# The down projection of a SwiGLU feed-forward as seven-product blocks in the gate/up pipeline

### What does this kernel compute?

```
def merge_and_ffn(x, attn_o, gla_o, gr, gate_a, gate_b, gla_on_g, w_oa, w_ob, w_o,
                  norm2_g, w_gu, w_down):
    ...
    x = x + merged @ w_o
    hn = rms_norm(x, norm2_g)
    gt, up = jnp.split(hn @ w_gu, 2, axis=-1)
    return x + (jax.nn.silu(gt) * up) @ w_down
```

### Which lines change?

The down weights now go through the block pipeline as well. A part of n gate/up blocks is followed by four down blocks, each for two output tiles of 128 features; its two weight halves are the two halves of the part's rows, so a product takes n/2 k-steps. The parts become 6, 8, 8, which are 11 k-steps over a layer. Gate/up tiles are ordered so that tiles of the two halves alternate, and each pair makes the seven operands of the down products: three are the plain results, four are differences (P5, P7, P6, P4 below), each with a high and a low part. The operands take the space of the panel weights, so the next layer's first three panels are loaded only in the last down block, and its norm splits from the third tile on run beside the next layer's first two panels. The output tiles of the last layer are transposed and stored beside the down blocks, the last two after the last block.

```diff
-FF_PARTS = (8, 8, 6)
+FF_PARTS = (6, 8, 8)
...
-    first = 0
-    for part, n in enumerate(FF_PARTS):
-        for m in range(KD):
-            out.append(("down", (part, m), [("w_ffn_down", first * P, n, m * P, P, 0)]))
-        first += n
...
+def ff_blocks():
+
+    out, first = [], 0
+    for part, n in enumerate(FF_PARTS):
+        out += [("gu", part, s, first + s % 2 * (n // 2) + s // 2) for s in range(n)]
+        out += [("dn", part, j, 2 * j) for j in range(KD // 2)]
+        first += n
+    return out
...
+    order = [("P1", 0), ("P5", 0), ("P2", 0)]
+    for i in range(N_BLOCK):
+        follows, first_down = i + 1 < N_BLOCK, i - 1 in LAST_GU
+        order += [("P6", i)] if i not in LAST_GU else []
+        order += [("P2", i)] if first_down else []
+        order.append(("P3", i))
+        if i in LAST_GU:
+            order += [("P7", i), ("P4", i), ("P1", i + 1), ("P5", i + 1)]
+            continue
+        order += [("P1", i + 1)] if follows else []
+        order.append(("P7", i))
+        order += [("P2", i + 1), ("P5", i + 1)] if follows else []
+        order += [("P6", i + 1)] if i + 1 in LAST_GU else []
+        order.append(("P4", i))
...
+MID_HIGHS = ("P1", "P5", "P3", "P7", "P6", "P2", "P4")
+MID_SUMS = ("P5", "P7", "P6", "P4")
+MID_DVE = ("P1", "P3", "P2")
...
+            self.add("fup", i)
+            if kind == "gu" and at % 2:
+                self.add("mid_sum", "P7", i)
+                self.add("mid_sum", "P6", i)
+            if n < N_BLOCK and not last_gu:
+                self.product("P5", n)
+                if n == N_BLOCK - 1 and self.layer < DEPTH - 1:
+                    self.add("wload", base + N_LAYER + 1)
+                    self.add("wload", base + N_LAYER + 2)
+            self.low_sum("P6", n)
+            if kind == "gu" and at % 2:
+                self.add("mid_low", "P3", i)
...
+            self.add("fmid", i)
+            if kind == "gu":
+                self.add("mid_sum", "P4" if at % 2 else "P5", i)
+            if last_gu:
+                self.add("mid_low", "P2", i)
+                self.ff_sums(n, ("S3",))
+            if ff_last_part(i) and self.layer < DEPTH - 1 and at in (1, 2):
+                self.layer += 1
+                self.close_down(at - 1)
+                self.layer -= 1
+            if i == N_BLOCK - 2 and self.layer < DEPTH - 1:
+                self.weights(base + N_LAYER)
...
+        if self.layer == DEPTH - 1:
+            self.y(KD - 2)
+            self.y(KD - 1)
...
+                if self.layer and p < base + 2 and i % 2 == 0 and left:
+                    self.close_down(left.pop(0))
...
+                    if kind == "wload":
+                        last = "P1" if step[1] % N_LAYER == 0 else "P5"
+                        e.wait_ge(ff_done, ff_no(last, N_BLOCK - 1) + 1)
+                        load_panel(step[1])
...
+                    for k in range(ff_k(b)):
+                        if kind_b == "dn":
+                            hi, lo = (x[:, k, :] for x in mid_ops[FF_PARTS[part], name])
+                            if at_b == 0:
+                                e.wait_ge(*mid_lo_no(name, sum(FF_PARTS[:part]) // 2 + k))
...
+                    elif kind == "mid_sum":
+                        _, name, i = step
+                        hi, lo = mid_op(name, i)
+                        e.wait_ge(mid_hi_done, mid_hi_no(name, i))
+                        e.tensor_tensor(lo, MID_AT[name], hi.bitcast(F32), ALU.subtract).then_inc(mid_lo_too, 1)
...
+                def add_x(b, side):
+
+                    _, part, _, m = FF_BLOCKS[b]
+                    m += side
+                    e.tensor_tensor(halves(x_t[:, m, :]), ff_x, halves(x_t[:, m, :]), ALU.add).then_inc(x_added, 1)
+                    e.wait_ge(x_added, nth(KD + part * KD + m + 1, X_ADDS))
...
                         e.tensor_tensor(ff_x, ff_x, halves(rstd[:]), ALU.mult).then_inc(ff_gate_in, 1)
+                        if FF_BLOCKS[b][0] == "dn":
+                            e.wait_ge(ff_gate_in, ff_block(b) + 1)
+                            add_x(b, 0)
...
+                        if not gu:
+                            add_x(b, 1)
...
+                    elif kind == "mid_sum":
+                        _, name, i = step
+                        x, y = {"P5": ("half1", "half0"), "P7": ("half1_odd", "half1"), "P6": ("half1_odd", "P5"),
+                                "P4": ("half0", "P6")}[name]
+                        e.tensor_tensor(MID_AT[name], MID_AT[x], MID_AT[y], ALU.subtract).then_inc(mid_summed, 1)
+                        e.wait_ge(mid_summed, mid_sum_no(name, i))
```

More of the change, by code:

```diff
@@ L213, with ff_last_part, ff_k @@
 GAIN_LOADS = 3
-def ff_products():
[L218 to L227, removed]
+def ff_blocks():
[5 more added lines that the diff above has]
+    return out
+FF_BLOCKS = ff_blocks()
+N_BLOCK = len(FF_BLOCKS)
+LAST_GU = tuple(i for i in range(N_BLOCK - 1) if FF_BLOCKS[i][0] == "gu" and FF_BLOCKS[i + 1][0] == "dn")
+PAIR_OF = {i: n // 2 for n, i in enumerate(i for i in range(N_BLOCK) if FF_BLOCKS[i][0] == "gu")}
+N_PAIR = FF_TILES // 2
+def ff_last_part(i):
+    return FF_BLOCKS[i][0] == "dn" and FF_BLOCKS[i][1] == len(FF_PARTS) - 1
+def ff_k(i):
+    return 4 if FF_BLOCKS[i][0] == "gu" else FF_PARTS[FF_BLOCKS[i][1]] // 2
+def ff_products():
+    order = [("P1", 0), ("P5", 0), ("P2", 0)]
[12 more added lines that the diff above has]
+        order.append(("P4", i))
     return order
@@ L233 @@
 FF_COPIED = [x for x in FF_ORDER if x[0] in ("P1", "P5", "P6", "P7")]
-FF_SUMS = [(s, b) for b in range(FF_TILES) for s in ("S1", "S2", "S4", "S3")]
+FF_SUMS = [(s, b) for b in range(N_BLOCK) for s in ("S1", "S2", "S4", "S3")]
 FF_SUM_OF = {"P5": "S1", "P6": "S2", "P7": "S3", "P3": "S4"}
@@ L302, in start @@
             self.open(("rs", kind), 0 if kind == "rgv" else 3)
-        self.weights(p + 1)
+        if (p + 1) % N_LAYER:
+            self.weights(p + 1)
         self.add("panel", p)
@@ L399, in prepare @@
         self.add("fprep", name, b)
-        if name == "P4" and b + 3 < FF_TILES:
+        if name == "P4" and b + 3 < N_BLOCK:
             self.add("fload", "up", b + 3)
@@ L405, in ff_sums, with ffn @@
     def ff_sums(self, b, sums):
-        if b < FF_TILES:
+        if b < N_BLOCK:
             for s in sums:
                 self.add("fsum", s, b)
[L410 to L428, removed]
+            if "S3" in sums and b >= 1 and b + 2 < N_BLOCK:
+                self.add("fload", "gate", b + 2)
+    def ffn(self, base):
+        self.product("P1", 0)
+        self.product("P5", 0)
+        self.product("P2", 0)
+        for i in range(N_BLOCK):
+            kind, part, at, _ = FF_BLOCKS[i]
+            last_gu, first_down, n = i in LAST_GU, i - 1 in LAST_GU, i + 1
+            if not last_gu:
+                self.product("P6", i)
+            if first_down:
+                self.product("P2", i)
+            if i and ff_last_part(i - 1) and self.layer == DEPTH - 1:
+                self.y(2 * (at - 1))
+            self.ff_sums(n, ("S1",))
+            if i:
+                self.add("flow", i - 1)
+            self.ff_sums(n, ("S2", "S4") if last_gu else ("S2",))
+            self.product("P3", i)
+            if i == 0:
                 self.rstd(2)
@@ L431, in ff_part @@
                 self.open(("fX", 1), 3, 0)
[L432 to L458, removed]
+            self.add("fgate", i)
@@ new lines, in ffn @@
+            if n < N_BLOCK and not last_gu:
+                self.product("P1", n)
+                if n == N_BLOCK - 1 and self.layer < DEPTH - 1:
+                    self.add("wload", base + N_LAYER)
+            if kind == "gu":
+                self.n_gated += 1
+                self.gate_tmp(("gate", i), "gate_used", self.n_gated)
+                self.add("fsigmoid", i)
+            if i and ff_last_part(i - 1) and self.layer == DEPTH - 1:
+                self.y(2 * at - 1)
+            self.low_sum("P5", n)
@@ new lines, in ffn @@
+            if not last_gu:
+                self.ff_sums(n, ("S4", "S3"))
+            self.product("P7", i)
+            if kind == "gu":
+                self.add("fgated", i)
+            if n < N_BLOCK and not last_gu:
+                self.product("P2", n)
+            self.add("fup", i)
+            if kind == "gu" and at % 2:
+                self.add("mid_sum", "P7", i)
+                self.add("mid_sum", "P6", i)
+            if n < N_BLOCK and not last_gu:
+                self.product("P5", n)
+                if n == N_BLOCK - 1 and self.layer < DEPTH - 1:
+                    self.add("wload", base + N_LAYER + 1)
+                    self.add("wload", base + N_LAYER + 2)
@@ new lines, in ffn @@
+            self.low_sum("P6", n)
+            if kind == "gu" and at % 2:
+                self.add("mid_low", "P3", i)
+            if n in LAST_GU:
+                self.product("P6", n)
+            self.product("P4", i)
+            if last_gu:
+                self.product("P1", n)
```

(150 more changed lines are left out.)

133 lines of the change are left out of this document (65 added, 68 removed).

### What does the profiler show before the change?

The page is one execution under the profiler, slowest core; times in us unless marked ns, Lnnn a source line. Parts: engine busy times, 40 slices in busy tenths (PEclk is TensorE's granted clock), DMA queues, the critical chain, the costliest instruction groups (busy, mean ns, idle before and its releaser), DMA issues.

```text
span 1794.7 us, 33304 instructions
## 1 busy us (share of the span) xinstructions
PE 1733.5 (97%) x12738; PEld 1626.0 (91%) x12738; DVE 1092.1 (61%) x2137; ACT 799.0 (45%) x1544; POOL 782.9 (44%) x510
## 2 busy tenths in 40 slices
PE   7998999999999999999999999999999999999998
PEld 6885997889999999999988869978899999999998
DVE  2858685464687547537537677835647773574463
ACT  5443214564466336426434322336645652462352
POOL 2323451523447446446333334425234563563452
PEclk9999999999999999999999999999999999999999
DMA  4232234214323423413222222441323233234112
GB/s 157 69 88 70 71 84 120 71 37 130 95 65 95 113 59 95 121 40 89 63 74 75 65 72 76 106 117 48 93 85 94 72 95 106 60 95 115 55 52 80
DMA packets 263303, 151.06 MB, mean 84 GB/s; under 512 B 15910, under 2 KB 255594, under 8 KB 263146
## 3 DMA queue, kind: packets, MB, share of 16 engines
q1 hardware_dynamic: 262968, 148.86, 29.9%
q10 hardware_dynamic: 178, 0.07, 0.0%
HBM read 141.53 MB, written 7.37 MB: 83 GB/s over the span
## 4 chain that ended last, share of the span: by engine, by line
PE 81%; DVE 11%; ACT 4%; issue 3%; DMA 1%; SPq 0%; POOL 0%; ACTq 0%; DVEq 0%
PE prod L1480 38%; PE prod L1536 8%; PE prod L1537 8%; PE prod L1538 8%; PE prod L1424 2%; PE prod L1425 2%; PE prod L1426 2%; PE aux L1893 1%; PE aux L1881 1%; PE aux L1856 1%; ACT w_hi L2032 1%; DVE aux L2657 1%; PE aux L1654 1%; PE aux L1829 1%; PE aux L1811 1%
## 5 line engine op out<-in xcount | busy, mean ns | idle before, releaser
L1917 POOL TENSOR_TENSOR w_lo<-w_raw,w_hi 128x1024 fp32r<-128x1024 f32 (+2 forms) x160 | 369.2, 2307 | 719.9 <-ACT w_hi L2032 707.3
L2032 ACT ACTIVATE w_hi<-w_raw 128x1024 fp32r<-128x1024 f32 (+2 forms) x159 | 162.0, 1019 | 271.3 <-PE prod L1480 244.5
L1480 PE MATMUL prod<-in_hi,w_hi 128*128 128x288 f32 x1024 | 233.8, 310 | 6.9 <-DVE in_lo L2411 3.1
L1480 PE MATMUL prod<-in_hi,w_lo 128*128 128x288 f32 x1024 | 220.1, 297 | 0.0
L1480 PE MATMUL prod<-in_lo,w_hi 128*128 128x288 f32 x1024 | 219.8, 296 | 0.0
L1480 PE MATMUL prod<-mid_hi,w_hi 128*128 128x288 f32 x960 | 207.6, 298 | 2.5 <-DVE mid_lo L2411 2.5
L1536 PE MATMUL prod<-t_hi,ff_hi 128*128 128x288 f32 x704 | 208.6, 296 | 1.2 <-ACT in_sum L2086 0.6
L1537 PE MATMUL prod<-t_lo,ff_hi 128*128 128x288 f32 x704 | 207.9, 295 | 0.0
L1538 PE MATMUL prod<-t_hi,ff_lo 128*128 128x288 f32 x704 | 207.1, 294 | 0.0
L1480 PE MATMUL prod<-mid_lo,w_hi 128*128 128x288 f32 x960 | 206.3, 296 | 0.0
L1480 PE MATMUL prod<-mid_hi,w_lo 128*128 128x288 f32 x960 | 206.3, 296 | 0.0
(11 more groups left out here) (334 smaller groups left out, 3785.3 us busy)
## 6 DMA issues: line engine op xcount, KB each, us to landing
w_raw<-in_w_in SPq DMA_DIRECT2D x72, 512.0 KB, 3.9
ff_gate<-in_w_ffn_gu SPq DMA_DIRECT2D x44, 512.0 KB, 5.2
ff_up<-in_w_ffn_gu SPq DMA_DIRECT2D x44, 512.0 KB, 4.0
w_raw<-in_w_ffn_down SPq DMA_DIRECT2D x32, 512.0 KB, 3.8
w_raw<-in_w_o SPq DMA_DIRECT2D x16, 512.0 KB, 3.8
w_raw<-in_w_ffn_down SPq DMA_DIRECT2D x16, 384.0 KB, 3.3
k_pages<-in_cache_k SPq DMA_DIRECT2D x32, 128.0 KB, 2.1
v_pages<-in_cache_v SPq DMA_DIRECT2D x32, 128.0 KB, 2.0
```

The source lines that it names most:

```text
L1480: ins = e.matmul(slot(g)[:, h, :], w[:, slot_w, i * P:(i + 1) * P], a[:, i, h * HALF:(h + 1) * HALF], start=first, stop=last)
L1917: e.tensor_tensor(w_lo[:, p % 2, 0:n], w_raw[:, p % RAW_RING, 0:n], w_hi[:, p % 2, 0:n].bitcast(F32), ALU.subtract).then_inc(w_lo_done, 1)
L2032: e.activation(w_hi[:, p % 2, 0:n], w_raw[:, p % RAW_RING, 0:n], ACT.Copy).then_inc(w_hi_done, 1)
```

### How fast was the old version?

| | |
|---|---|
| time, median of 3 runs | 1795.66 us (1794.69 to 1796.27) |
| span of the profiled execution | 1794.7 us |
| TensorE matmul busy | 1733.5 us, 97% |
| VectorE busy | 1092.1 us, 61% |
| ScalarE busy | 799.0 us, 45% |
| GpSimd busy | 782.9 us, 44% |
| DMA | 151.06 MB, mean 84 GB/s |

### Did it help?

The edit cost 3.5% of the run time.

The changed kernel took 1858.52 us (median of 5, 1858.04 to 1859.03) against 1796.26 us of the kernel before beside it: 1.035 of its time, 95% interval 1.0338 to 1.0362, so 62 us slower where 24 us faster was forecast.

What follows compares the result with a forecast made beforehand. The prediction took TensorE to set the time where the change acts: 1795.7 - 34.8 + 8 + 5 + 2 + 1.5 = 1777 us. Since part of the waits would overlap with slack, it put the likeliest at 1772 us, range 1760 to 1786.

Steps and rivals of the forecast that it cites:

- The saving in products: Down projection: 2112 matmuls in both layers become 1848; the 264 that go, at 0.132 us, save 34.8 us.
- the price of VectorE's new work: Pair of gate/up blocks: 7 x 0.47 - 2 x 0.76 = 1.8 us in 22 us, VectorE near 88%, mostly taken by slack.
- The 5 us added for queueing: Part changes and odd blocks: queueing was to add 5 us.
- The 8 us added: Six-tile part's down blocks: 8.3 us of products fail to hide VectorE's work by about 1 us in 8 blocks.
- The way to a slower end that was named: VectorE limits all 68 blocks, each 0.7 us past its products, with a late first panel: about 1810 us; slower 0.05.
- The 2 us added for the later start of the next layer: Between layers: the next layer's weights and splits start later, adding 2 us.
- The 1.5 us at the end: End of the kernel: the last pair of output tiles closes together behind the last add, adding 1.5 us.

Runs made afterwards that it cites:

- run 152: Not a kernel or experiment: "run" is a verb here, for stretches without waits that make 152 to 154 products in 20 us.

### Why was the prediction wrong?

The main cause: VectorE instructions that read both operands from SBUF waited for GpSimd instructions that read SBUF. With GpSimd's subtractions in the feed-forward blocks replaced by fills, which only write (the low parts they made are then left out), the changed kernel took 1781.14 us instead of 1858.52, by the ratios to the kernel before 76 us less, with VectorE's program untouched. The same replacement in the kernel before gave 1794.18 against 1796.20 us (ratio 0.9982 to 1.0001), nothing clear of the spread. The Trainium skill, "SBUF — State Buffer", section "Who interferes with whom", states the rule: a VectorE instruction with two SBUF inputs contends with a GpSimd instruction that reads SBUF, not with one that only writes it. The trace agrees: the sum of two weight halves took 1675 ns beside subtractions and 700 ns beside fills.

- The saving in products was right. 264 matmuls went, 34.8 us at 0.132 us; stretches without waits run 152 to 154 products in 20 us as before.
- The step that failed is the price of VectorE's new work. For a pair of gate/up blocks, 22 us of products, the prediction took 0.47 us for each of seven new instructions from a row whose operand lay in PSUM, took off 1.5 us for two remainders that go, which left 1.8 us, and put VectorE near 88%, with most of it in slack. The new ones read both operands from SBUF: between 640 and 700 us the 16 of them took 7.3 + 3.6 + 3.5 = 14.4 us, 0.90 us each, so a pair costs 7 x 0.90 - 1.5 = 4.8 us. Older instructions with two SBUF operands grew too, 879 to 1675 and 615 to 1277 ns, another 2.9 us a pair for the two blocks. That is 7.7 us a pair instead of 1.8, where VectorE had 2.2 us of slack a block, 4.4 a pair. VectorE stood at 19.5 of 20 us, and TensorE made 132 to 145 products there instead of 152. With the fills the new ones took 0.45 to 0.46 us: the price was right for a GpSimd that does not read SBUF.
- The 5 us added for queueing at the part changes and in odd blocks were far too few. In the first feed-forward TensorE waited 34 us for ScalarE's copies and VectorE's remainders, about 20 of them at the three part changes, the longest 4.7 us; behind that one the clock was at 1.2 GHz for 5 us. With the fills 8.7 us of waits were left there, all at the part changes. Listing ScalarE's copy of P7 in a part's last gate/up block ahead of its waits gained about 2 us alone by the ratios, not clear of the spread (1854.84 us), and 8 us once the fills had shortened VectorE's chain (1773.03 us).
- The 8 us added because the short down blocks of the six-tile part would not hide VectorE's work were not there. In the first layer their windows are full (150 to 152 products in 20 us), and so are those of the first eight-tile part (152 to 154); in the last part four waits of 0.3 to 0.5 us make 1.5 us. The way to a slower end that was named, VectorE as the limit in all 68 blocks and 1810 us, had the right engine and in part the wrong place: gate/up blocks and part changes, hardly the down blocks.
- The 2 us added for the later start of the next layer were 6.1. TensorE waited 1.5 and 1.8 us there, and the granted clock was 0.72 and 0.60 in the two 5 us windows from 945 us on. The 1.5 us at the end, where the last two output tiles close together, were 0.8.

With the fills the change still brings only 13 us, not 34.8: 8.7 us of waits at the part changes of each layer and the lower clock behind some of them (0.91 to 0.97 in four of the 20 us windows) take most of the rest. What was not tried is a schedule that keeps GpSimd's subtractions and avoids the meetings, or one with an operand of each new instruction in PSUM, so how much of the 76 us a complete kernel can have back is open.

### What carries over to other kernels?

When an instruction of VectorE is priced from a row, compare where both operands lie, not only the shape: with one operand in PSUM 288 columns took 0.44 to 0.47 us here whatever GpSimd did, with both in SBUF up to 1.55 us beside a subtraction on GpSimd. Moving results from PSUM to SBUF to keep them longer can so cost more than the added instructions. Before work is added to an engine with slack, list what runs beside it, and expect the wait to reach the instructions that were there already: the sum of two weight halves went from 879 to 1675 ns.

### What was not expected of the hardware?

Taking work away from GpSimd made the kernel slower: with four of its subtractions per pair of blocks turned into fills of 0.34 us it took 1872.17 us instead of 1858.52. VectorE's busy time stayed as it was (1372.1 instead of 1373.5 us), since its instructions then met the other subtractions, of 1.3 to 1.5 us, one after another; why TensorE waited longer is not shown. GpSimd is held up as well: a subtraction of 512 columns that took 1.29 us beside VectorE instructions with an operand in PSUM took 1.50 and 1.73 us where it alternated with those that read both from SBUF. Even small instructions wait: one of 64 columns with both tensor operands in SBUF, 0.28 us elsewhere, took 2.50 us beside a GpSimd subtraction of 2.41 us at the start of the next layer. After a TensorE idle of 4.7 us the granted clock stayed at 0.50 for about 5 us, in which 21 products ran instead of 38.
